# Gate and up products of all feed-forward pairs with tokens stationary and 512 weight columns moving

## The chip, the cores and the metric

One core of one Trainium2 chip runs the whole kernel. The metric is the time of one execution in device microseconds (us), as the median of several runs. TensorE multiplies: one operand (128 x 128) is loaded and stands still, the other moves through it column by column, and the sums land in PSUM, eight banks of 512 fp32 columns. ScalarE and VectorE do the elementwise work, GpSimd a few small steps, and SyncE (SP) issues the weight transfers. Each engine takes its instructions in the written order and waits on semaphores. Both levels of TensorE's clock, 2.4 and 1.2 GHz, appear in the profile as a granted clock of 1.00 and 0.50.

## The reference, cut to what matters

256 tokens of width 1024 go through two small networks one after the other. Four mixers and six feed-forward stages alternate; the mixers (a gated recurrence, attention with relative bias, a short convolution, and sparse attention over a shared key and value table) are not touched here. A feed-forward stage is this, with `d_ff` = 2816 in all six:

```python
def swiglu(h, w13, w2):
    g, u = jnp.split(h @ w13, 2, axis=-1)
    return ((jax.nn.silu(g) * u) @ w2).astype(h.dtype)
...
        h = h + swiglu(rms_norm(h, norm_ffn[layer]), ffn_w13[layer], ffn_w2[layer])
```

The last four stages add half of the product instead of all of it. All numbers are fp32.

## The kernel before

**Precision.** The matmuls take operands of the type fp32r, and the kernel splits each fp32 operand into a high part (a rounded copy, made by ScalarE) and a low part (the rest, made by VectorE by subtraction), and each product is three matmuls: high x high, high x low, low x high. For a chunk of weights (1 MB, 128 x 2048 in SBUF) that is `split` on ScalarE (line 614, writes `whi`) and `split` on VectorE (line 1042, writes `wlo`). For the normalised tokens it is `x_high` and `x_low`; for the hidden values it is `high_part` and `low_part`.

**Stages.** `PHASES` runs hgrn, ffn0, moba, ffn1, final, ffn2, conv, ffn3, kv, ffn4, nsa, ffn5. At a feed-forward stage's start the tokens lie normalised and turned (feature on partitions, `xhi` and `xlo`, 8 blocks of 128 features by 256 tokens). There are 11 pairs; pair i holds 256 gate columns and 256 up columns of the first weight matrix, and 256 rows of the second one, the down matrix.

**Two forms of the gate and up product.** `across` (line 1563) holds weights stationary and moves 256 tokens: 48 matmuls for gate or for up, and the result has hidden features on partitions, as the down product needs it. `along` (line 1576) holds a tile of 128 tokens stationary and moves 512 columns, gate and up side by side: 24 matmuls for a tile, 48 for both, and the result has tokens on partitions. `along` first runs through eight blocks with high tokens times high and low weights, and asks for its second half of the weights at the fifth block (`if k % 4 == 0: parts.append(weights(...))`); then come eight matmuls with low tokens, and `between` is called after three of these. Only the first pair uses `along` (banks 0 and 1); its hidden values are turned back by `hidden_turn` (line 1678), two 128 x 128 transposes for each tile into bank 6. Pairs 1 to 10 use `across`, gate in bank 4 and up in bank 5.

**Order on TensorE** (`ffn`, line 1658): first pair along, tile 0 and tile 1; turn 0; gate of pair 1; turn 1; up of pair 1; down product of pair 0; then in turn gate of pair i+1, down of pair i, up of pair i+1. `down` (line 1662) takes 12 matmuls of 512 columns for a token tile and sums in banks 0 to 3. At the end the down products of pairs 9 and 10 come tile by tile, and the first turn of the next stage's tokens (`turn`) stands near the end of the last one.

**Order on ScalarE and VectorE.** `activate` (line 679) is silu of the gate, `multiply` (line 1115) its product with up. For pairs 1 to 10 each is one instruction of 512 columns. In the first pair it is one for each tile, and the splits of pair 1's two chunks stand ahead of the first and ahead of the second: `split(name, "g", 1)`, silu of tile 0, `split(name, "u", 1)`, silu of tile 1, `split(name, "d", 0)`. At the stage's end VectorE splits the next stage's first chunk ahead of `multiply` and `low_part` of pair 10; behind these stand `add` (line 1124, into the residual `h`) and `normalise` (line 1065) for the next stage.

**Buffers.** Raw weights have a ring of 3 chunks: SP (`load`, line 486) may load chunk n when chunk n-3 has been split in both parts. Split weights have a ring of 4: ScalarE may split chunk s when chunk s-4 has been used by TensorE (`chunk_used`).

Of the kernel before, what the change touches and what calls it, by code (L numbers as in the profile page):

```python
# [71 lines left out]
def constants():  # L72
# [12 lines left out]
    for tt in range(TT):  # L85
# [24 lines left out]
MIXERS = ["hgrn", "moba", "conv", "nsa"]  # L110
BY_TILE = [(name, kind) for name in PHASES for kind in
           {"hgrn": (), "final": (), "moba": ("first", "v"), "kv": ("first", "win"), "nsa": ("first", "q")}.get(name, ("first",))]


class Chunks:
# [23 lines left out]
    def plan(self):  # L139
        for name in PHASES:  # L140
# [6 lines left out]
            elif name.startswith("ffn"):  # L147
                self.add(name, "first", 0, transfers=2)
                self.add(name, "first", 1, transfers=2)
                self.add(name, "g", 1)  # L150
                self.add(name, "u", 1)
                self.add(name, "d", 0)
                for i in range(2, PAIRS):
                    self.add(name, "g", i)
                    if i < PAIRS - 1:
                        self.add(name, "d", i - 1)
                    self.add(name, "u", i)
                self.add(name, "d", PAIRS - 2)
# [49 lines left out]
def build(nc, w, out):  # L208

    with ExitStack() as ctx:  # L210
# [272 lines left out]
        def _(sp):  # L483
# [41 lines left out]
            def ffn(name):  # L525
                up, down = ffn_up[int(name[3:])], ffn_down[int(name[3:])]
                pair = up.rearrange("(k p) (two n) -> p k two n", p=P, two=2)
                for n in range(2):
                    load(pair[:, 4 * n:4 * n + 4, :, 0:CW], name, "first", n)
                load(columns(up, CW), name, "g", 1)  # L530
                load(columns(up, F_FF + CW), name, "u", 1)
                load(down_rows(down, 0), name, "d", 0)
                for i in range(2, PAIRS):
                    load(columns(up, i * CW), name, "g", i)
                    if i < PAIRS - 1:
                        load(down_rows(down, (i - 1) * CW), name, "d", i - 1)
                    load(columns(up, F_FF + i * CW), name, "u", i)
                load(down_rows(down, (PAIRS - 2) * CW), name, "d", PAIRS - 2)
                load(down_rows(down, (PAIRS - 1) * CW), name, "d", PAIRS - 1)
# [71 lines left out]
        def _(act):  # L611
# [63 lines left out]
            def ffn(name):  # L675
                base = at.hids
                at.hids += PAIRS + 1

                def activate(i):
                    if i == PAIRS - 1 or i >= 1:  # L680
                        act.wait_ge(chunk_used, chunks.number[name, "g", i] + 1)
                        act.wait_ge(hid_ready, base + i + 1)
                    act.activation(silu[:], by_two(ps[:, 4, :]), ACT.Silu).then_inc(silu_ready, 1)  # L683

                def high_part(i):
                    if i == 1:
                        act.wait_ge(chunk_used, chunks.number[name, "d", 0] + 1)
                    act.wait_ge(hid_ready, base + i + 2)
                    act.activation(xhi[:, 0:2, :] if i == PAIRS - 1 else hhi[:], hid[:], ACT.Copy).then_inc(hhi_ready, 1)  # L689

                split(name, "g", 1)
                for t in range(TT):
                    if t == 1:
                        split(name, "u", 1)
                    wait_tile(t, name, "first")
                    act.activation(silu[:, t, :], ps[:, t, 0:CW], ACT.Silu).then_inc(silu_ready, 1)
                split(name, "d", 0)
                for i in range(1, PAIRS - 1):
                    split(name, "g", i + 1)
                    activate(i)  # L700
                    if i == 1:
                        act.wait_ge(hid_turned, 2 * FFNS.index(name) + 2)
                        act.activation(hhi[:], by_two(ps[:, 6, :]), ACT.Copy).then_inc(hhi_ready, 1)
                    if i < PAIRS - 2:
                        split(name, "d", i)
                    else:
                        split(name, "u", i + 1)
                    high_part(i)
                    if i < PAIRS - 2:
                        split(name, "u", i + 1)  # L710
                split(name, "d", PAIRS - 2)
                activate(PAIRS - 1)
                split(name, "d", PAIRS - 1)
                after = FOLLOWS.get(name)
# [317 lines left out]
        def _(dve):  # L1032
# [76 lines left out]
            def ffn(name):  # L1109
                alpha = 1.0 if name in ("ffn0", "ffn1") else 0.5  # L1110
                base = at.hids
                at.hids += PAIRS
                silus = FFNS.index(name) * (PAIRS + 1)

                def multiply(i):
                    dve.wait_ge(silu_ready, silus + 2 + i)
                    dve.wait_ge(chunk_used, chunks.number[name, "u", i] + 1)
                    dve.tensor_tensor(hid[:], silu[:], by_two(ps[:, 5, :]), ALU.mult).then_inc(hid_ready, 1)  # L1118

                def low_part(i, dst=hlo[:], high=hhi[:], src=hid[:]):  # L1120
                    dve.wait_ge(hhi_ready, base + i + 1)
                    dve.tensor_tensor(dst, src, high.bitcast(F32), ALU.subtract).then_inc(hlo_ready, 1)  # L1122
# [11 lines left out]
                for t in range(TT):  # L1134
# [922 lines left out]
```

## Time and profile before

| | us |
|---|---|
| median of 3 runs (lowest, highest) | 1731.88 (1731.41, 1732.63) |
| the profiled execution's own time | 1731.59 |
| its span in the profile | 1729.8 |
| TensorE busy with matmuls | 1686.8 |
| VectorE busy | 938.9 |
| ScalarE busy | 720.4 |
| mean granted TensorE clock | 0.989 |

The profile shows one execution. Matmuls overlap in TensorE's pipeline, so that the duration of one (some 0.28 us for 256 columns, 0.39 for 512) is longer than its slot, the distance from its start to that of the next; the slot is what counts in a dense stream. A row of the timeline that ends in x8 joins eight instructions; its second number then runs from the first one's start to the last one's end. A bracket at a row's end tells how long the engine was idle before it and what released it.

### The profile page before, as it was taken

What the parts mean: (1) busy time and instruction counts of PE and PEld (TensorE: products, weight loads), DVE (VectorE), ACT (ScalarE), POOL (GpSimd) and SP (SyncE); (2) the same over time, 40 slices, a digit from 0 to 9 for tenths busy, and PEclk for the clock granted to TensorE, in tenths of its full rate; (3) what the DMA queues carried; (4) which work ended last, traced back from release to release, by engine and by line L of the source; (5) the groups of instructions that cost most, each with busy time, mean ns of one, the idle gap of its engine ahead of it and who ended that gap; (6) DMA issues with size and microseconds to landing.
All of it is one profiled execution on the core that took longest, in us unless ns stands there. A gap on an engine that the chain in (4) does not pass through costs nothing.

```text
span 1729.8 us, 26204 instructions
## 1 busy us (share of the span) xinstructions
PE 1686.8 (98%) x11476; PEld 1535.9 (89%) x11484; DVE 938.9 (54%) x928; ACT 720.4 (42%) x822; POOL 58.8 (3%) x72
## 2 busy tenths in 40 slices
PE   8998999999899999999999999999999999999999
PEld 6987899989789998899989799998999987689998
DVE  5476545455554445645476654555454586754444
ACT  5404433443543434433353443435443334743432
POOL 0023000000000000000000000000000020000000
PEclk8999999999999999999999999999999998999999
DMA  9543555557436465545455465556654535036461
GB/s 289 188 75 120 183 171 198 168 179 235 146 107 215 155 218 171 196 169 204 162 185 193 156 207 185 193 178 193 215 191 175 176 121 171 2 120 213 155 218 74
DMA packets 221650, 297.16 MB, mean 172 GB/s; under 512 B 7403, under 2 KB 184767, under 8 KB 221536
## 3 DMA queue, kind: packets, MB, share of 16 engines
q1 hardware_dynamic: 215256, 284.39, 49.1%
q10 hardware_dynamic: 6280, 11.09, 2.8%
q8 instruction: 91, 1.49, 0.4%
q14 instruction: 23, 0.19, 0.0%
HBM read 291.27 MB, written 3.15 MB: 170 GB/s over the span
## 4 chain that ended last, share of the span: by engine, by line
PE 89%; DVE 5%; ACT 3%; DMA 2%; issue 1%; SPq 0%; ACTq 0%; DVEq 0%
PE ps L1672 20%; PE ps L1570 16%; PE ps L1573 16%; PE ps L1571 16%; PE ps L1592 3%; PE ps L1586 3%; PE ps L1587 3%; DVE wlo L1054 2%; PE ps L1625 2%; PE ps L1627 2%; PE ps L1626 2%; ACT whi L623 1%; DMA raw<-in_hgrn_w_out 1%; PE ps L1608 1%; PE ps L1950 1%
## 5 line engine op out<-in xcount | busy, mean ns | idle before, releaser
L1054 DVE TENSOR_TENSOR wlo<-raw,whi 128x2048 fp32r<-128x2048 f32 (+2 forms) x270 | 602.5, 2251 | 240.0 <-ACT whi L623 239.4
L1570 PE MATMUL ps<-xhi,whi 128*128 128x256 f32 x2432 | 599.4, 284 | 2.8 <-DVE xlo L1080 2.8
L1571 PE MATMUL ps<-xhi,wlo 128*128 128x256 f32 x2432 | 598.2, 283 | 0.0
L623 ACT ACTIVATE whi<-raw 128x2048 fp32r<-128x2048 f32 (+1 forms) x265 | 498.0, 1900 | 105.7 <-DMA raw<-in_hgrn_w_out 40.6
L1570 PEld LDWEIGHTS ps<-xhi,whi 128*128 128x128 f32 x2432 | 467.7, 192 | 5.4 <-issue 3.3
L1571 PEld LDWEIGHTS ps<-xhi,wlo 128*128 128x128 f32 x2432 | 468.0, 192 | 2.2
L1573 PE MATMUL ps<-xlo,whi 128*128 128x256 f32 x2432 | 342.2, 283 | 0.0
L1573 PEld LDWEIGHTS ps<-xlo,whi 128*128 128x128 f32 x2432 | 314.5, 192 | 0.0
L689 ACT ACTIVATE hhi<-hid 128x512 fp32r<-128x512 f32 x54 | 34.1, 632 | 512.1 <-DVE hid L1118 461.1
L1118 DVE TENSOR_TENSOR hid<-silu,ps 128x512 f32<-128x512 f32 x60 | 41.3, 688 | 320.6 <-PE ps L1573 320.6
L1672 PE MATMUL ps<-whi,hhi 128*128 128x512 f32 x480 | 187.5, 391 | 0.0
L1672 PE MATMUL ps<-wlo,hhi 128*128 128x512 f32 x480 | 187.5, 391 | 0.0
L1672 PE MATMUL ps<-whi,hlo 128*128 128x512 f32 x480 | 186.7, 389 | 0.0
L1672 PEld LDWEIGHTS ps<-whi,hlo 128*128 128x128 f32 x480 | 90.1, 188 | 19.2
L1672 PEld LDWEIGHTS ps<-whi,hhi 128*128 128x128 f32 x480 | 90.4, 188 | 17.1
L1672 PEld LDWEIGHTS ps<-wlo,hhi 128*128 128x128 f32 x480 | 90.4, 188 | 16.5
L1586 PE MATMUL ps<-whi,xhi 128*128 128x512 f32 x208 | 81.4, 391 | 0.5 <-issue 0.3
L1587 PE MATMUL ps<-wlo,xhi 128*128 128x512 f32 x208 | 81.0, 390 | 0.0
L1122 DVE TENSOR_TENSOR hlo<-hid,hhi 128x512 fp32r<-128x512 f32 x54 | 37.4, 693 | 65.7 <-ACT hhi L689 65.7
L683 ACT ACTIVATE silu<-ps 128x512 f32<-128x512 f32 x60 | 36.0, 599 | 59.6 <-PE ps L1573 59.6
L1625 PE MATMUL ps<-whi,xhi 128*128 128x512 f32 x128 | 52.5, 410 | 4.2 <-DVE xlo L1264 2.1
L1592 PE MATMUL ps<-whi,xlo 128*128 128x512 f32 x208 | 53.8, 394 | 0.0
(221 smaller groups left out, 1334.7 us busy)
## 6 DMA issues: line engine op xcount, KB each, us to landing
raw<-in_ffn_w_gate_up SPq DMA_DIRECT2D x80, 1024.0 KB, 5.6
raw<-in_ffn_w SPq DMA_DIRECT2D x62, 1024.0 KB, 5.5
raw<-in_ffn_w_down SPq DMA_DIRECT2D x44, 1024.0 KB, 5.7
raw<-in_hgrn_w_in SPq DMA_DIRECT2D x16, 1024.0 KB, 5.7
raw<-in_moba_w_in SPq DMA_DIRECT2D x12, 1024.0 KB, 5.3
raw<-in_conv_w_in SPq DMA_DIRECT2D x10, 1024.0 KB, 5.2
raw<-in_ffn_w_gate_up SPq DMA_DIRECT2D x16, 512.0 KB, 5.0
raw<-in_kv_w SPq DMA_DIRECT2D x6, 1024.0 KB, 5.0
```

What stands on the lines that cost most here:

```text
L623: act.activation(whi[s % WRING][:, 0:width], raw[n % RING][:, 0:width], ACT.Copy).then_inc(split_hi, 1)
L1054: ins = dve.tensor_tensor(wlo[s % WRING][:, part], raw[n % RING][:, part], whi[s % WRING][:, part].bitcast(F32), ALU.subtract)
L1118: dve.tensor_tensor(hid[:], silu[:], by_two(ps[:, 5, :]), ALU.mult).then_inc(hid_ready, 1)
L1122: dve.tensor_tensor(dst, src, high.bitcast(F32), ALU.subtract).then_inc(hlo_ready, 1)
L1570: pe.matmul(out, hi[:, k, tile], xhi[:, k, :], start=k == 0, stop=False)
L1571: pe.matmul(out, lo[:, k, tile], xhi[:, k, :], start=False, stop=False)
L1573: mm = pe.matmul(out, hi[:, k, tile], xlo[:, k, :], start=False, stop=k == KT - 1)
L1586: pe.matmul(out, xhi[:, k, tile], hi[:, k % 4, :], start=k == 0, stop=False)
L1587: pe.matmul(out, xhi[:, k, tile], lo[:, k % 4, :], start=False, stop=False)
L1592: mm = pe.matmul(out, xlo[:, k, tile], parts[k // 4][0][:, k % 4, :], start=False, stop=k == KT - 1)
L1625: pe.matmul(out, xhi[:, kk, tile], hi[:, k, :], start=kk == 0, stop=False)
L1672: mm = pe.matmul(out, a[:, k, tile], b[:, k, part], start=first and k == 0 and n == 0, stop=last and k == 1 and n == 2, skip_group_check=True)
```

## The change

The chunks of gate and up columns are no longer loaded as 256 gate columns and 256 up columns over all 1024 features, but as two halves of 512 features with gate and up side by side (two transfers of 512 KB for each), as the first pair's were. All pairs run `along`: the first one in banks 0 and 1, the others in banks 4 and 5. Silu and multiply work on one token tile at a time; the hidden values of every pair are turned by `hidden_turn` into bank 6, and the high and low parts are taken from there. On TensorE, turn 0 of pair i stands inside the second tile's product, turn 1 between the two tiles of the down product of pair i-1. ScalarE and VectorE split the next pair's first half one pair ahead, and its second half behind both silus of the present pair. At the end of a stage the last down products are ordered anew.

```diff
 (order of chunks, the same on SP's side)
-                self.add(name, "g", 1)
-                self.add(name, "u", 1)
-                self.add(name, "d", 0)
...
+                for i in range(PAIRS):
+                    for n in range(2):
+                        self.add(name, pair_key(i), n, transfers=2)
+                    if i:
+                        self.add(name, "d", i - 1)
                 self.add(name, "d", PAIRS - 1)
 (ScalarE)
+                def activate(i, t):
+                    wait_tile(t, name, pair_key(i))
+                    if i:
+                        act.wait_ge(hid_ready, 2 * (base + i - 1) + t + 1)
+                    act.activation(silu[:, t, :], ps[:, (4 if i else 0) + t, 0:CW], ACT.Silu).then_inc(silu_ready, 1)
 
                 def high_part(i):
...
+                    if i and i < PAIRS - 1:
+                        act.wait_ge(chunk_used, chunks.number[name, "d", i - 1] + 1)
+                    act.wait_ge(hid_turned, 2 * (base + i + 1))
+                    act.activation(xhi[:, 0:2, :] if i == PAIRS - 1 else hhi[:], by_two(ps[:, 6, :]), ACT.Copy).then_inc(hhi_ready, 1)
...
+                split(name, pair_key(1), 0)
+                for i in range(PAIRS):
+                    for t in range(TT):
+                        activate(i, t)
+                    if i < PAIRS - 1:
+                        split(name, pair_key(i + 1), 1)
                         split(name, "d", i)
...
+                        high_part(i)
+                        if i < PAIRS - 2:
+                            split(name, pair_key(i + 2), 0)
+                        else:
+                            split(name, "d", PAIRS - 1)
                 if after:
                     split(after, "first", 0)
                 high_part(PAIRS - 1)
 (VectorE: the same order, with multiply(i, t) for activate and low_part for high_part)
+                def multiply(i, t):
+                    dve.wait_ge(silu_ready, 2 * (base + i) + t + 1)
+                    if i:
+                        dve.wait_ge(hid_turned, 2 * (base + i - 1) + t + 1)
+                    dve.tensor_tensor(hid[:, t, :], silu[:, t, :], ps[:, (4 if i else 0) + t, CW:2 * CW], ALU.mult).then_inc(hid_ready, 1)
...
                 if after:
                     split(after, "first", 0)
-                dve.wait_ge(hlo_ready, base + PAIRS - 1)
-                multiply(PAIRS - 1)
-                low_part(PAIRS - 1, xlo[:, 0:2, :], xhi[:, 0:2, :])
+                low_part(PAIRS - 1)
 (TensorE)
+                def hidden_turn(i, t):
+                    if t == 0 and i:
+                        pe.wait_ge(hlo_ready, base + i)
+                    pe.wait_ge(hid_ready, 2 * (base + i) + t + 1)
...
-                along(1, 1, name, "first")
-                hidden_turn(0)
-                across(4, name, "g", 1)
-                hidden_turn(1)
-                across(5, name, "u", 1)
...
+                along(1, 1, name, "first", between=lambda: hidden_turn(0, 0))
+                for i in range(1, PAIRS):
+                    along(4, 0, name, pair_key(i), between=None if i > 1 else lambda: hidden_turn(0, 1))
+                    along(5, 1, name, pair_key(i), between=lambda: hidden_turn(i, 0))
+                    if i < PAIRS - 1:
+                        pe.wait_ge(hlo_ready, base + i)
+                        down(0, i - 1, first=i == 1)
+                        hidden_turn(i, 1)
+                        used(down(1, i - 1, first=i == 1), name, "d", i - 1)
                 after = FOLLOWS.get(name)
...
+                pe.wait_ge(hlo_ready, base + PAIRS - 1)
+                down(0, PAIRS - 2)
+                hidden_turn(PAIRS - 1, 1)
+                down(1, PAIRS - 2, halves=(0,))
+                pe.wait_ge(hlo_ready, base + PAIRS)
+                down(0, PAIRS - 1, xhi, xlo, last=True)
+                used(down(1, PAIRS - 2, halves=(1,)), name, "d", PAIRS - 2)
+                between = None
+                if after and name != "ffn1":
+                    between = lambda: turn(after, 0)
+                used(down(1, PAIRS - 1, xhi, xlo, last=True, between=between), name, "d", PAIRS - 1)
```

## Rows read from the trace of the kernel before

**Rows 1.** Page: busy time, share of the span and instructions of TensorE and others.
```profile
PE 1686.8 (98%) x11476; PEld 1535.9 (89%) x11484; DVE 938.9 (54%) x928; ACT 720.4 (42%) x822; POOL 58.8 (3%) x72
```

**Rows 2.** Page: the chain that ended last, share by engine.
```profile
PE 89%; DVE 5%; ACT 3%; DMA 2%; issue 1%; SPq 0%; ACTq 0%; DVEq 0%
```

**Rows 3.** The chain in order of time: start us, us, what; two inner pairs.
```profile
244.21 5.47 PE ps L1672 x24
261.19 5.47 PE ps L1672 x24
```

**Rows 4.** Timeline, TensorE, an up product: start us, us of all, line, operation.
```profile
356.19 1.12 PE L1573 MATMUL ps<-xlo,whi 128*128 128x256 f32 x8
357.15 0.28 PE L1570 MATMUL ps<-xhi,whi 128*128 128x256 f32 x1
```

**Rows 5.** Timeline, TensorE, start of the first feed-forward stage.
```profile
198.46 0.39 PE L1586 MATMUL ps<-whi,xhi 128*128 128x512 f32 x1
...
203.91 0.38 PE L1681 MATMUL ps<-const,hid 128*128 128x128 f32 x2
215.85 0.40 PE L1672 MATMUL ps<-whi,hhi 128*128 128x512 f32 x1
```

**Rows 6.** Timeline, ScalarE and VectorE, same stage.
```profile
204.10 0.39 ACT L696 ACTIVATE silu<-ps 128x256 f32<-128x256 f32 x1 [0.63 <-PE ps L1592]
204.38 1.91 ACT L623 ACTIVATE whi<-raw 128x2048 fp32r<-128x2048 f32 x1
205.71 0.42 DVE L1137 TENSOR_TENSOR hid<-silu,ps 128x256 f32<-128x256 f32 x1
206.32 2.29 DVE L1054 TENSOR_TENSOR wlo<-raw,whi 128x2048 fp32r<-128x2048 f32 x1 [0.20 <-ACT whi L623]
```

**Rows 7.** Timeline, TensorE and VectorE, end of the first feed-forward stage.
```profile
371.19 0.39 PE L1672 MATMUL ps<-whi,hlo 128*128 128x512 f32 x1
...
372.07 0.50 PE L1672 MATMUL ps<-whi,xhi 128*128 128x512 f32 x1 [0.50 <-DVE xlo L1122]
372.41 0.40 PE L1672 MATMUL ps<-wlo,xhi 128*128 128x512 f32 x1
...
374.95 0.39 PE L1672 MATMUL ps<-whi,hhi 128*128 128x512 f32 x1
...
379.71 1.03 PE L1608 MATMUL ps<-const,xn 128*128 128x128 f32 x8
380.50 0.48 PE L1672 MATMUL ps<-whi,xhi 128*128 128x512 f32 x1
380.82 0.39 PE L1672 MATMUL ps<-wlo,xhi 128*128 128x512 f32 x1
...
371.33 0.69 DVE L1122 TENSOR_TENSOR xlo<-hid,xhi 128x512 fp32r<-128x512 f32 x1 [0.70 <-ACT xhi L689]
...
377.90 1.42 DVE L1073 SCALAR_TENSOR_TENSOR xn<-h,rstd,gain 128x512 f32<-128x512 f32 x2 [0.93 <-POOL rstd L992]
```

**Rows 8.** Page: transfers by source, KB each, us from issue to landing.
```profile
raw<-in_ffn_w_gate_up SPq DMA_DIRECT2D x16, 512.0 KB, 5.0
```

**Rows 9.** Waits of TensorE: us in total, times, longest; the seven over 2.0.
```profile
PE ps L1811 <- DVE nmax L1287: 4.0, 1, 4.0
...
PE ps L1625 <- DVE xlo L1379: 2.1, 1, 2.1
```

**Rows 10.** Windows: us; PE, PEld, DVE, ACT, POOL busy; granted clock; DMA share, GB/s.
```profile
156.00:158.00 2.00, 2.00 (x19) 2.00 (x20) 1.69 (x1) 0.73 (x2) 0.00 (x0) 1.00 0.00 0
...
958.00:960.00 2.00, 2.00 (x6) 1.52 (x6) 2.00 (x1) 0.00 (x0) 0.00 (x0) 0.50 1.05 344
```

**Rows 11.** Timeline, TensorE, behind the waits of 1.77 and 2.1 us.
```profile
155.90 0.46 PE L1790 MATMUL ps<-arena,xn 128*128 128x128 f32 x2 [1.77 <-ACT arena L741]
...
957.03 0.53 PE L1626 MATMUL ps<-wlo,xhi 128*128 128x512 f32 x1
...
960.67 0.39 PE L1626 MATMUL ps<-wlo,xhi 128*128 128x512 f32 x1
```

More of the change, by code:

```diff
@@ L110, with pair_key @@
 MIXERS = ["hgrn", "moba", "conv", "nsa"]
+def pair_key(i):
+    return f"pair{i}" if i else "first"
 BY_TILE = [(name, kind) for name in PHASES for kind in
-           {"hgrn": (), "final": (), "moba": ("first", "v"), "kv": ("first", "win"), "nsa": ("first", "q")}.get(name, ("first",))]
+           {"hgrn": (), "final": (), "moba": ("first", "v"), "kv": ("first", "win"), "nsa": ("first", "q"), "conv": ("first",)}
+           .get(name, [pair_key(i) for i in range(PAIRS)])]
 class Chunks:
@@ L527, in ffn @@
                 pair = up.rearrange("(k p) (two n) -> p k two n", p=P, two=2)
[L528 to L535, printed above, removed]
+                for i in range(PAIRS):
+                    for n in range(2):
+                        load(pair[:, 4 * n:4 * n + 4, :, i * CW:(i + 1) * CW], name, pair_key(i), n)
+                    if i:
                         load(down_rows(down, (i - 1) * CW), name, "d", i - 1)
-                    load(columns(up, F_FF + i * CW), name, "u", i)
-                load(down_rows(down, (PAIRS - 2) * CW), name, "d", PAIRS - 2)
                 load(down_rows(down, (PAIRS - 1) * CW), name, "d", PAIRS - 1)
@@ L691, in ffn @@
[L691 to L704, printed above, removed]
-                        split(name, "d", i)
[L706 to L710, printed above, removed]
@@ L1110, in ffn, with low_part @@
                 alpha = 1.0 if name in ("ffn0", "ffn1") else 0.5
[L1111 to L1120, printed above, removed]
+                base = FFNS.index(name) * PAIRS
+                after = FOLLOWS.get(name)
+                def multiply(i, t):
+                    dve.wait_ge(silu_ready, 2 * (base + i) + t + 1)
+                    if i:
+                        dve.wait_ge(hid_turned, 2 * (base + i - 1) + t + 1)
+                    dve.tensor_tensor(hid[:, t, :], silu[:, t, :], ps[:, (4 if i else 0) + t, CW:2 * CW], ALU.mult).then_inc(hid_ready, 1)
+                def low_part(i):
                     dve.wait_ge(hhi_ready, base + i + 1)
-                    dve.tensor_tensor(dst, src, high.bitcast(F32), ALU.subtract).then_inc(hlo_ready, 1)
+                    dst, high = (xlo[:, 0:2, :], xhi[:, 0:2, :]) if i == PAIRS - 1 else (hlo[:], hhi[:])
+                    dve.tensor_tensor(dst, by_two(ps[:, 6, :]), high.bitcast(F32), ALU.subtract).then_inc(hlo_ready, 1)
                 def add(t):
@@ L1658, in ffn, with down @@
             def ffn(name):
-                silus = FFNS.index(name) * (PAIRS + 1)
-                hids = FFNS.index(name) * PAIRS
-                def down(t, i, high=hhi, low=hlo, first=False, last=False, between=None):
+                base = FFNS.index(name) * PAIRS
+                def down(t, i, high=hhi, low=hlo, first=False, last=False, between=None, halves=(0, 1)):
                     hi, lo = weights(name, "d", i, k=2)
                     tile = slice(t * P, (t + 1) * P)
-                    for half in range(2):
+                    for half in halves:
                         out = ps[:, 2 * t + half, :]
@@ L1701, in ffn @@
-                pe.wait_ge(silu_ready, silus + PAIRS)
-                across(4, name, "g", PAIRS - 1)
-                pe.wait_ge(hid_ready, silus + PAIRS)
-                across(5, name, "u", PAIRS - 1)
-                after = FOLLOWS.get(name)
-                for t in range(TT):
-                    pe.wait_ge(hlo_ready, hids + PAIRS - 1)
-                    mm = down(t, PAIRS - 2)
-                    if t == 1:
-                        used(mm, name, "d", PAIRS - 2)
-                    pe.wait_ge(hlo_ready, hids + PAIRS)
-                    between = None
-                    if t == 1 and after and name != "ffn1":
-                        between = lambda: turn(after, 0)
-                    mm = down(t, PAIRS - 1, xhi, xlo, last=True, between=between)
```

67 lines of the change are left out of this document (14 added, 53 removed).

## Prediction

> **What bounds the kernel now.** I read the page's busy times first, then the chain of waits, then the feed-forward stages piece by piece. TensorE is busy for 1686.8 of the 1729.8 us [rows 1], and 89% of the chain that ended last is TensorE's own work, against 5% VectorE and 3% ScalarE [rows 2]. So a microsecond taken off TensorE's stream counts, and a microsecond for which TensorE waits counts as well. The chain shows the feed-forward stage as a beat: the down product of one pair starts 16.98 us after that of the pair before, and all inner pairs of the six stages repeat that figure [rows 3]. The reader should see that this beat is nothing but matmuls: 48 moving 256 tokens for gate, 48 for up, 24 moving 512 columns for down, with no wait between.
>
> **The change, part by part.**
>
> Products. A 256-token matmul takes a slot of 0.120 us (eight in 0.96 us, from the start of the first to the start of the next form) [rows 4]. A 512-column matmul with tokens stationary stands already in the first pair: 24 of them from 198.46 to 203.91, 5.45 us, 0.227 each [rows 5]. Old: 96 x 0.120 = 11.52 us for a pair. New: 2 x 5.45 = 10.90 us. Saved 0.62 us, for 10 pairs in 6 stages 37.2 us.
>
> Transposes. The new product has tokens on partitions, so each of pairs 1 to 10 gets two turns of two transposes, which only the first pair had. Their slot is shown: from 203.91 to 215.85 stand two turns and the 96 matmuls of pair 1, 11.94 - 11.52 = 0.42 us [rows 5]. 60 pairs: 25.2 us. There, a 256-token matmul follows; after a longer turn a 512-column matmul follows, eight transposes take 0.79 us and the next matmul starts only 0.32 us later instead of 0.23 [rows 7], so two transposes would cost 0.20 + 0.09 = 0.29 us. I take the 0.21 of the same operation and keep 0.29 (+9.6 us in all) as the dear end. A cheaper end is the 0.20 without any tail (-1.2 us).
>
> So the inner pairs should run at 16.98 - 0.62 + 0.42 = 16.78 us and give back 12.0 us, if nothing stalls in them. Their cover: call E the end of the second token tile's gate and up product. Silu of that tile now waits for E, and so does everything queued behind it on ScalarE: the split of the next pair's second half, the split of the down weights, the high part. VectorE's product stands ahead of the same splits. Silu and product end about 1.0 us after E (0.19 + 0.39 + 0.42, [rows 5, 6]), and the turn that needs them is behind 2.7 us of down product. The split chain for the next pair's second half (ScalarE 1.91, VectorE 2.29 [rows 6]) ends 4.75 us after E, and TensorE asks for it after 5.7 us of down products and turn plus 8 matmuls (1.8 us), at 7.5 us. 2.7 us of slack: no stall. ScalarE has three splits, two silus and one high part in a beat, about 7 us of 16.8; VectorE some 8.5. Transfers carry the same bytes; a chunk in two transfers of 512 KB, as the first pair has them, lands in 5.0 us [rows 8], their buffers come free 7 us and more before they are needed, and SP's two issues in place of one are hidden by that.
>
> Start of a stage. Here that cover is missing. After the first pair no down product follows; TensorE goes straight into pair 1, whose second weight half is wanted after 8 matmuls, at E + 1.82 us. Before, ScalarE split pair 1's two chunks ahead of and between the two silus; now the second split stands behind the silu that waits for E. Summed from rows: silu starts E + 0.19 (203.91 to 204.10) [rows 5, 6], the next ScalarE instruction 0.28 later (204.38), it takes 1.91, VectorE starts 0.03 later (206.32), takes 2.29 [rows 6], and TensorE starts 0.05 after VectorE's end (371.33 + 0.69 to 372.07) [rows 7]. That is E + 4.75. TensorE stands still for 2.93 us; the first matmul after a stall has a slot of 0.34 instead of 0.23 [rows 7], so 3.04 us a stage, 18.2 us for six. What comes next there (down weights, high part, low part of pair 0, split of pair 2) I followed to the turn of pair 1: its product is ready some 0.2 us ahead.
>
> End of a stage. Before, the low part of the last pair came too late by 0.65 us (371.42, the end of the slot of the matmul at 371.19, to 372.07), queued behind the split for the next stage [rows 7]. Now silu and product of the last tile, then that split, then the low part follow E on VectorE: E + 0.19 + 0.28 + 1.91 + 0.03 + 2.29, then 0.69 for the low part: E + 5.4. TensorE has 12 down matmuls, a turn and 6 more to do, to E + 4.3. Stall 1.05, so 0.4 more than before. Then one half of a down product was moved ahead of the last pair's first tile. The first turn of the next stage stands behind normalising: in the run before it was ready 4.42 us after the tile's down product ended (374.95, normalised at 377.90 + 1.42), and 21 matmuls hid it (379.71) [rows 7]. Now 15 are left, 3.4 us, so the turn waits 1.0 us. Together 1.4 us for four stages; the second stage, where warming matmuls and another normalising stand at that place, I put at 0.8, the last, with no stage behind it, at 0.3. Sum 6.7 us.
>
> Clock. Idle TensorE can lose its clock. Of the waits in the trace seven are over 2.0 us (4.0 down to 2.1 [rows 9]), and each was followed by a stretch in which the granted clock was 0.50; the one behind the last 2.1 us stands in [rows 10]. After 1.77 us it stayed 1.00 [rows 10, 11]. One of 2.1 us stands just ahead of dense 512-column matmuls: from 957.03 to 960.67 nine of them took 3.64 us where 9 x 0.227 = 2.04, so 1.6 us were lost [rows 11]. The stall at a stage's start is about 2.8 us of idle array (its last matmul ends inside the 2.93). Seven of seven would say six falls; but most of the seven lie in thin stretches, while here both sides are dense. The cost lies between 0 and 9.6 us; I take four falls, 6.4 us. In a sentence by itself: the Trainium skill (TensorE: Matmul & The Clock Gate, Part 1: The HAM clock gate) says the gate's window is free-running, so that the moment of a change varies from run to run, which this trace alone cannot show and which would make the number of falls vary too.
>
> Sum against the profiled execution's own 1731.6 us (span 1729.8 and 1.8 around it; the median of the runs is 0.3 above it): -37.2 + 25.2 + 18.2 + 6.7 + 6.4 = +19.3, so **1751 us**.
>
> **The rivals.**
> First, **the other side: the first pair's weights are in time**. If the second split were done within 1.82 us of E, the inner pairs decide: 1731.6 - 12.0 + 6.7 = 1726, or 1720 if the end of the stage costs nothing either. For it speaks that the old order shows no wait in this place; against it, that ScalarE and VectorE take instructions in the written order, and that 1.91 + 2.29 alone exceed 1.82.
> Second, **stalls, but the clock holds**: 1731.6 + 12.9 = 1744.5. For it speaks the 1.77 us wait after which the clock stayed; against it, that none over 2.0 us was survived.
> Third, **turns dearer, or more falls**: with 0.29 us a turn, 1751 + 9.6 = 1760; with six falls 1754.
> Fourth, **no gain in moving 512**. The Trainium skill (TensorE: Matmul & The Clock Gate, Part 2, Back-to-back issue gap) gives a gap of N / 2.4 + 2.5 ns: an estimate from that page is 109 ns for 256 and 216 ns for 512 columns, hence 10.5 against 10.4 us a pair, and turns that cost more than they bring. By it the inner pairs would lose 0.3 us each, and the time would be near 1781. The rows as a mechanism: if each matmul had no fixed cost beside its columns, halving their number would give nothing, and the pairs would cost the turns alone, 1731.6 + 25.2 + 31.3 = 1788. The trace disagrees: 0.120 and 0.227 [rows 4, 5], a fixed 13 ns on each.
>
> **How the numbers follow.** Forecast (stalls with two to six falls, 1748 to 1754) 0.58; clock holds or falls once (1744 to 1747) 0.15; dearer turns or longer slow stretches (1754 to 1762) 0.16; first rival 0.09, of which 0.06 ends clearly faster and 0.03 mixes a smaller stall with the gain and comes out near no change; fourth 0.02. A measurement of this kernel can tell 0.2%, 3.5 us, from no change. That gives slower 0.91, same 0.03, faster 0.06. The range takes in the second rival and most of the third: 1742 to 1761.
>
> **What would show it.** In the profile of the changed kernel: a distance of 16.8 us between down products of inner pairs; six waits of TensorE of about 2.8 us, released by VectorE's weight split, 1.8 us into pair 1; granted clock 0.50 behind some of them; at five stage ends two waits of about 1 us, one released by the low part and one by normalising. It is wrong if the inner beat is not 16.8 (turns or matmuls mis-sized), or if the waits at the start are shorter than 2 us (an order of queues that I misread).

## The result, and the profile after

The changed kernel takes 1755.0 us (median of 4 runs, 1753.5 to 1756.3) beside 1732.3 us for the kernel before: ratio 1.0129, with a 95% interval of 1.0117 to 1.0141. It is slower by 22.7 us; 1751 had been predicted, within 1742 to 1761. The profiled execution took 1753.5 us, its span 1751.7, against 1731.6 and 1729.8 before.

The page of the changed kernel, busy times, chain shares and the weight transfers:

```profile
PE 1686.6 (96%) x8836; PEld 1407.5 (80%) x8844; DVE 943.6 (54%) x988; ACT 728.6 (42%) x882; POOL 59.2 (3%) x72
...
PE 87%; DVE 6%; ACT 4%; DMA 2%; issue 1%; POOL 0%; SPq 0%; ACTq 0%; DVEq 0%; POOLq 0%
...
raw<-in_ffn_w_gate_up SPq DMA_DIRECT2D x176, 512.0 KB, 4.8
```

TensorE has a quarter fewer instructions than in [rows 1], yet the same busy time to 0.2 us: what it saved on matmuls, it spent on turns and on matmuls at the lower clock. Its share of the span fell from 98% to 96%: the 22 us by which the span grew are time in which it stands still. The transfers land as fast as in [rows 8], although there are now 176 of this size.

Where it waits, longest totals (engine, line, what it waited for: us in total, times, longest); the first three lines are of the changed kernel, the last is of the kernel before:

```profile
PE ps L1561 <- DVE wlo L1038: 17.5, 7, 2.9
...
PE ps L1583 <- DVE xn L1057: 4.6, 6, 3.5
PE ps L1646 <- DVE xlo L1107: 4.4, 5, 0.9
...
PE ps L1672 <- DVE xlo L1122: 2.5, 5, 0.5
```

The first line is new. L1561 is the high x high matmul of `along`, L1038 VectorE's weight split. Six of the seven waits are 2.86 to 2.88 us, one at each stage's start. The third line is the low part at a stage's end; before (the last line), it cost 2.5 us in five waits of 0.5. The second is the first turn of the next stage's tokens; its 3.5 lies at the kernel's start and has nothing to do with the change.

**A stage's start.** Timelines of the changed kernel, first feed-forward stage: TensorE, then ScalarE, then VectorE (start us, us, what, idle time before and its releaser). Before, the same place is [rows 5, 6].

```profile
203.79 0.39 PE L1561 MATMUL ps<-whi,xhi 128*128 128x512 f32 x1
...
205.40 0.39 PE L1562 MATMUL ps<-wlo,xhi 128*128 128x512 f32 x1
208.65 0.47 PE L1561 MATMUL ps<-whi,xhi 128*128 128x512 f32 x1 [2.86 <-DVE wlo L1038]
...
203.99 0.38 ACT L679 ACTIVATE silu<-ps 128x256 f32<-128x256 f32 x1 [2.68 <-PE ps L1567]
204.27 3.70 ACT L619 ACTIVATE whi<-raw 128x2048 fp32r<-128x2048 f32 x2
...
204.41 0.42 DVE L1102 TENSOR_TENSOR hid<-silu,ps 128x256 f32<-128x256 f32 x1 [2.14 <-ACT silu L679]
206.21 4.49 DVE L1038 TENSOR_TENSOR wlo<-raw,whi 128x2048 fp32r<-128x2048 f32 x2 [1.38 <-ACT whi L619]
```

Read it as a chain. The first pair ends at 203.79 (the prediction's E). ScalarE had been idle for 2.68 us, waiting for that to run its silu; only then does it start the split that TensorE will need (the first half of the joined row at 204.27), VectorE follows at 206.21, and TensorE, which ran out of weights after eight matmuls, goes on at 208.65. That is E + 4.86; 4.75 was predicted.

**The clock behind the wait.** Windows of the changed kernel (us; busy times of PE, PEld, DVE, ACT, POOL; granted clock; DMA share, GB/s): five around the first stage's wait, and the one behind the third stage's.

```profile
206.00:208.00 2.00, 0.00 (x0) 0.00 (x0) 1.79 (x1) 1.97 (x2) 0.00 (x0) 1.00 0.36 128
208.00:210.00 2.00, 1.35 (x5) 1.19 (x6) 2.00 (x2) 0.00 (x0) 0.00 (x0) 0.91 0.15 26
210.00:212.00 2.00, 2.00 (x6) 1.53 (x5) 0.70 (x1) 0.00 (x0) 0.00 (x0) 0.50 0.92 271
212.00:214.00 2.00, 2.00 (x9) 1.53 (x9) 0.10 (x1) 0.73 (x2) 0.00 (x0) 0.74 1.13 358
214.00:216.00 2.00, 2.00 (x10) 1.69 (x9) 0.89 (x2) 1.94 (x2) 0.00 (x0) 1.00 0.79 305
...
720.00:722.00 2.00, 2.00 (x11) 1.61 (x10) 1.63 (x1) 0.00 (x0) 0.00 (x0) 1.00 0.72 190
```

The clock is still 1.00 while TensorE stands idle, and falls to 0.50 a microsecond after it has gone back to work (in the other four stages that lost it, 0.2 to 1.0 us after): from 210 to 212 the window holds six matmuls, where it holds eleven behind the third stage's wait. Five of the six waits were followed by such a stretch, the third stage's was not, though it was as long (2.88 us).

**An inner pair and a stage's end.** The chain in order of time (start us, us, what), changed kernel, two inner pairs of the first stage and one of the fourth; then TensorE and VectorE at the end of the first stage, which in the kernel before is [rows 7].

```profile
236.89 2.73 PE ps L1646 x12
239.84 2.73 PE ps L1646 x12
253.70 2.73 PE ps L1646 x12
...
1019.39 2.73 PE ps L1646 x12
1022.33 2.77 PE ps L1646 x12
1036.23 2.75 PE ps L1646 x12
```
```profile
375.49 0.40 PE L1646 MATMUL ps<-whi,hlo 128*128 128x512 f32 x1
376.75 0.51 PE L1646 MATMUL ps<-whi,xhi 128*128 128x512 f32 x1 [0.86 <-DVE xlo L1107]
...
382.76 0.39 PE L1646 MATMUL ps<-whi,xlo 128*128 128x512 f32 x1
383.34 1.32 PE L1583 MATMUL ps<-const,xn 128*128 128x128 f32 x8 [0.20 <-DVE xn L1057]
384.42 0.48 PE L1646 MATMUL ps<-whi,xhi 128*128 128x512 f32 x1
...
376.01 0.68 DVE L1107 TENSOR_TENSOR xlo<-ps,xhi 128x512 fp32r<-128x512 f32 x1
...
382.54 1.42 DVE L1057 SCALAR_TENSOR_TENSOR xn<-h,rstd,gain 128x512 f32<-128x512 f32 x2 [0.93 <-POOL rstd L976]
```

The beat is 16.81 to 16.87 us (253.70 - 236.89 = 16.81; 1036.23 - 1019.39 = 16.84), down from 16.98 [rows 3]. Over the nine beats of a stage it averages 16.83 in four stages and 16.87 in the other two.

**Where the 22 us went.** The positions of TensorE's matmuls, the same points in both profiles, give this. A stage's start runs from the first matmul of its first pair to its first down product (23.74 us on average before; 28.14 to 28.17 in five stages after, 27.07 in the third); then come nine beats (152.82 before, 151.46 to 151.80 after); its end runs from there to the next stage's first matmul (12.6 us before, 13.8 to 13.9 after). The wait and the clock are told apart by the second run below, pair 1 by the first run's starts.

| six stages together, us | predicted | profile |
|---|---|---|
| wait at the start | +18.2 | +18.3 |
| clock behind it | +6.4 | +8.2 |
| third stage's pair 1, begun later | 0 | +0.5 |
| pair 1's product and its first turn | -2.5 | -1.6 |
| nine inner beats | -10.8 | -7.4 |
| end of a stage, with pair 10's second turn | +8.0 | +6.6 |
| outside the feed-forward stages | 0 | -2.6 |
| sum | +19.3 | +22.0 |

The prediction's -12.0 for products and turns stands here in three lines: pair 1's product and one turn in each start (6 x (0.21 - 0.62)), nine pairs in the beats (54 x (0.42 - 0.62)), and one turn in each end (6 x 0.21, beside the 6.7). Most of the third stage's 0.5 us lies at the first pair's turn, which the change has moved forward, into the second tile's product: there alone it waits for VectorE's product of the first tile, in the two runs that follow and the fourth as well.

```profile
713.28 0.44 PE L1657 MATMUL ps<-const,hid 128*128 128x128 f32 x2 [0.16 <-DVE hid L1102]
```

The row "outside" I take for no effect of the change: the mixers have waits of their own, and in the profiles of these kernels the rest of the span, without the stages, lies between 552 and 559 us. So below I compare stages, from the profiles, beside the timed ratios: the sum of all stages (with the key and value part that stands between the fourth and the fifth) is 1172.2 us before and 1196.8 after.

### The profile page after: what moved, and what is told of

The parts are those of the page before. It is cut to its first block, busy times and chain, and to the rows that moved or that the text cites. A ratio compares the mean times of both kernels' runs of the same rounds, so it can differ in the third digit from the quotient of the medians.

```text
span 1751.7 us, 21560 instructions
## 1 busy us (share of the span) xinstructions
PE 1686.6 (96%) x8836; PEld 1407.5 (80%) x8844; DVE 943.6 (54%) x988; ACT 728.6 (42%) x882; POOL 59.2 (3%) x72
## 4 chain that ended last, share of the span: by engine, by line
PE 87%; DVE 6%; ACT 4%; DMA 2%; issue 1%; POOL 0%; SPq 0%; ACTq 0%; DVEq 0%; POOLq 0%
PE ps L1646 19%; PE ps L1567 15%; PE ps L1561 15%; PE ps L1562 15%; PE ps L1545 3%; PE ps L1548 3%; PE ps L1546 3%; DVE wlo L1038 2%; ACT whi L619 2%; PE ps L1600 2%; PE ps L1602 2%; PE ps L1601 2%; PE ps L1657 2%; DMA raw<-in_hgrn_w_out 1%; PE ps L1583 1%
## 5 line engine op out<-in xcount | busy, mean ns | idle before, releaser
L1038 DVE TENSOR_TENSOR wlo<-raw,whi 128x2048 fp32r<-128x2048 f32 (+2 forms) x270 | 601.9, 2250 | 256.2 <-ACT whi L619 255.8
L1561 PE MATMUL ps<-whi,xhi 128*128 128x512 f32 x1168 | 458.4, 392 | 17.6 <-DVE wlo L1038 17.5
L1562 PE MATMUL ps<-wlo,xhi 128*128 128x512 f32 x1168 | 458.1, 392 | 0.0
L1567 PE MATMUL ps<-whi,xlo 128*128 128x512 f32 x1168 | 311.2, 399 | 0.0
L1561 PEld LDWEIGHTS ps<-whi,xhi 128*128 128x128 f32 x1168 | 220.6, 189 | 66.4 <-issue 20.5
L1562 PEld LDWEIGHTS ps<-wlo,xhi 128*128 128x128 f32 x1168 | 221.0, 189 | 46.0
L1545 PE MATMUL ps<-xhi,whi 128*128 128x256 f32 x512 | 126.0, 284 | 2.9 <-DVE xlo L1064 2.9
L1546 PE MATMUL ps<-xhi,wlo 128*128 128x256 f32 x512 | 125.6, 283 | 0.0
L1545 PEld LDWEIGHTS ps<-xhi,whi 128*128 128x128 f32 x512 | 98.2, 192 | 3.4 <-issue 3.4
L1546 PEld LDWEIGHTS ps<-xhi,wlo 128*128 128x128 f32 x512 | 98.2, 192 | 0.1
L1548 PE MATMUL ps<-xlo,whi 128*128 128x256 f32 x512 | 71.9, 283 | 0.0
```

Of the source, the lines that this page charges most:

```text
L1038: ins = dve.tensor_tensor(wlo[s % WRING][:, part], raw[n % RING][:, part], whi[s % WRING][:, part].bitcast(F32), ALU.subtract)
L1545: pe.matmul(out, hi[:, k, tile], xhi[:, k, :], start=k == 0, stop=False)
L1546: pe.matmul(out, lo[:, k, tile], xhi[:, k, :], start=False, stop=False)
L1548: mm = pe.matmul(out, hi[:, k, tile], xlo[:, k, :], start=False, stop=k == KT - 1)
L1561: pe.matmul(out, xhi[:, k, tile], hi[:, k % 4, :], start=k == 0, stop=False)
L1562: pe.matmul(out, xhi[:, k, tile], lo[:, k % 4, :], start=False, stop=False)
```

## The experiments

My theory: the loss is one missing cover (pair 1's second weight half is split too late) and the half clock behind it; the product's new form as such is a small gain, most of which the turns eat. The rivals: the new form is dearer throughout; the clock falls come from something else than the wait; or the order of the queues alone costs the time. Each ratio below is to the kernel before as it was run again beside that group of runs: 1732.6 us (17 runs) for the first four, 1731.4 (25 runs) for the last three.

**Split between the silus.** The changed kernel, but ScalarE and VectorE split pair 1's second half between their steps for tile 0 and tile 1 of the first pair, as the old order did.

```diff
 (ScalarE; VectorE the same around multiply)
                     for t in range(TT):
                         activate(i, t)
+                        if i == 0 and t == 0:
+                            split(name, pair_key(1), 1)
                     if i < PAIRS - 1:
-                        split(name, pair_key(i + 1), 1)
+                        if i:
+                            split(name, pair_key(i + 1), 1)
```

> The changed kernel with one order undone: at a stage's start the second weight half of pair 1 is split (high and low) between the silus of tile 0 and tile 1, as the kernel before did, instead of behind both. Theory (the six waits at the stages' starts come from that order): waits of 2.88 us released by the weight split vanish, 6 x 3.0 = 18 us, and with them the five stretches at half clock behind them, 5 x 1.6 = 8 us: 1755 - 26 = 1729 us, a little faster than before (ratio about 0.998). Rival 1 (TensorE waits there for something else too, a transfer or the down weights): the wait only moves, and the time stays over 1745. Rival 2 (the clock falls do not hang on these waits): 1755 - 18 = 1737.

Measured: 1729.8 us (12 runs), ratio to the kernel before 0.9984 (0.9973 to 0.9995). One line, moved on two engines, gave back the whole loss. The waits of this kernel's TensorE:

```profile
PE ps L1652 <- DVE xlo L1110: 4.4, 5, 0.9
...
PE ps L1589 <- DVE xn L1060: 3.5, 6, 2.4
```

The six waits for the weight split are gone, those at a stage's end are unchanged. A stage's start takes 23.4 to 23.5 us in five stages, 0.3 less than before the change (23.9 in the third), and the clock stays at 1.00 from 206 to 212 us:

```profile
206.00:208.00 2.00, 2.00 (x11) 1.64 (x10) 0.89 (x2) 2.00 (x2) 0.00 (x0) 1.00 0.99 318
208.00:210.00 2.00, 2.00 (x11) 1.65 (x10) 2.00 (x2) 0.01 (x1) 0.00 (x0) 1.00 0.76 305
210.00:212.00 2.00, 2.00 (x12) 1.58 (x11) 0.40 (x2) 0.00 (x0) 0.00 (x0) 1.00 0.28 79
```

So the falls belong to the waits. The stages sum to 1170.5 us: without the stall the new form is 1.7 us ahead of the old one in all, where the prediction's terms leave 5.3 (12.0 less the 6.7 of the stage ends).

**Matmuls in the wait.** The changed kernel with 12 matmuls on zeros (`keep_warm`) ahead of the late weights. The wait stays; only TensorE isn't idle in it.

```diff
                     wait_high(name, t, k)
+                    if warm and k == 4:
+                        keep_warm(warm)
...
-                    along(4, 0, ..., between=None if i > 1 else lambda: hidden_turn(0, 1))
+                    along(4, 0, ..., between=None if i > 1 else lambda: hidden_turn(0, 1), warm=12 if i == 1 else 0)
```

> The changed kernel, its waits left, but with 12 warming matmuls on zeros (512 columns, about 2.6 us) put into each of the six waits at the stages' starts, just ahead of the wait for the weights. The wait for VectorE stays as long. Theory (idle time costs the clock, and the clock costs 1.6 us a fall on top of the wait): no half clock behind these waits, 1755 - 5 x 1.6 = 1747 us. Rival (the granted clock behind the wait is not due to the idle time, or the slow stretch is hidden): 1755, no change.

Measured: 1749.1 us (4 runs), ratio 1.0102 (1.0087 to 1.0116). Its TensorE in the first stage, and the window behind:

```profile
204.72 2.54 PE L1578 MATMUL ps<-zero 128*128 128x512 bf16 x11
207.42 0.50 PE L1563 MATMUL ps<-whi,xhi 128*128 128x512 f32 x1 [0.16 <-DVE wlo L1038]
...
208.00:210.00 2.00, 2.00 (x10) 1.63 (x9) 1.57 (x1) 0.00 (x0) 0.00 (x0) 1.00 0.70 193
```

The trace holds 11 of the 12 matmuls. The clock is 1.00 behind the wait in all six stages. A stage's start took 26.49 to 26.55 us in five of them, 3.05 over the run before this one, which is the bare wait, and 1.6 under the 28.15 of the changed kernel, which is the fall. That is how the two lines of the table above were told apart. The third stage took 27.02, as against 27.07 in the changed kernel: it had no fall to lose. Filling the hole with matmuls recovers 5.9 of the 22.7 us, where 8 were expected; the weights are no earlier for it.

**Turns twice.** The first run's kernel, but every turn of pairs 1 to 10 is done twice: 240 more transposes.

```diff
-                    for k in range(2):
-                        mm = pe.transpose(...)
+                    for _ in range(2 if i else 1):
+                        for k in range(2):
+                            mm = pe.transpose(...)
```

> As e1_split_between, with each turn of pairs 1 to 10 made twice (four transposes for two; the second pair of transposes writes the same values over). 240 transposes more. Theory (a transpose costs its slot of 0.10 us on TensorE, nothing hides it): 24 us over e1_split_between, so near 1753, and inner pairs 0.4 us longer. Rival 1 (each costs its whole duration of 0.27 us): 65 us over it, 1794. Rival 2 (they are hidden beside weight loads): under 5 us over it.

Measured: 1752.9 us (4 runs), ratio 1.0119 (1.0105 to 1.0132), 23.1 more than the first run's kernel. The chain of this kernel:

```profile
249.26 2.72 PE ps L1652 x12
...
266.54 2.73 PE ps L1652 x12
```

The beat is 17.28 where it was 16.84 to 16.87: the four further transposes cost 0.41 to 0.45 us, some 0.105 each, and nothing hides them. By the medians it is 23.1 / 240 = 0.096. At that price the 240 transposes of the change's own turns would be worth about 25 us, as the prediction had it. The beat says more: 16.83 or 16.87 less 16.36 (16.98 - 0.62) leaves 0.47 to 0.51 us for its two turns, 28 to 30 us for all 120. What the prediction's sum had left out, and kept for its dear end alone, stands in the changed kernel's TensorE timeline:

```profile
239.46 0.39 PE L1657 MATMUL ps<-const,hid 128*128 128x128 f32 x2
239.60 0.48 PE L1646 MATMUL ps<-whi,hhi 128*128 128x512 f32 x1
239.92 0.39 PE L1646 MATMUL ps<-wlo,hhi 128*128 128x512 f32 x1
```

From the turn's start to the second matmul behind it are 0.46 us, 0.23 more than one slot of 0.227: the 512-column matmul right behind a turn has a slot of 0.32. That tail is paid once for each turn: behind eight transposes the slot is 0.32 as well [rows 7].

**The stage's end in halves.** The first run's kernel, but VectorE splits the next stage's first chunk in two halves, one on either side of pair 10's low part.

```diff
                 if after:
-                    split(after, "first", 0)
+                    split(after, "first", 0, parts=(0,))
                 low_part(PAIRS - 1)
+                if after:
+                    split(after, "first", 0, parts=(1,))
```

> As e1_split_between, with VectorE's split of the next stage's first chunk cut in two halves, one ahead of and one behind the low part of the last pair. Theory (at a stage's end the low part stands behind that split and TensorE waits 0.86 us for it): the wait shrinks to about 0.2 us in five stages, 0.75 + the slow first matmul stays, so 3.5 us under e1_split_between, near 1725.5. Rival (the next stage's normalising is late anyway and takes the gain back): same as e1_split_between within 1 us.

Measured: 1722.3 us (5 runs), ratio 0.9945 (0.993 to 0.996). The wait for the low part has left the list of waits, and the end of a stage went from 13.85 to 13.0 us in four stages. In the stages the gain over the first run is 4.8 us (1170.5 to 1165.7), above the 3.5 expected; the medians differ by 7.6. What they have beyond the stages I put down to the mixers, where the same wait keeps or loses the clock from one execution to another (see the last section); no run here shows that it is this. Its first stage's end:

```profile
373.85 0.40 PE L1654 MATMUL ps<-whi,hlo 128*128 128x512 f32 x1
374.27 0.50 PE L1654 MATMUL ps<-whi,xhi 128*128 128x512 f32 x1
...
380.30 0.39 PE L1654 MATMUL ps<-whi,xlo 128*128 128x512 f32 x1
380.89 1.32 PE L1591 MATMUL ps<-const,xn 128*128 128x128 f32 x8 [0.20 <-DVE xn L1060]
```

Between 373.85 and 374.27 there is now a slot of 0.42 instead of 1.26, and the turn waits as long as before (0.36 us between the end of the slot at 380.30 and 380.89).

**The end ordered anew.** The first run's kernel with the end rebuilt for its new work: the last turn stands in the middle of tile 0's down product of pair 9, high and low part stand ahead of the next stage's splits, these are cut in halves around add and normalise, and the down product of pair 9's tile 1 comes whole behind that of pair 10's tile 0.

```diff
 (ScalarE)
+                high_part(PAIRS - 1)
                 if after:
                     split(after, "first", 0)
-                high_part(PAIRS - 1)
...
 (VectorE)
-                if after:
-                    split(after, "first", 0)
                 low_part(PAIRS - 1)
...
-                split(after, "first", 1, parts=(0,))
+                split(after, "first", 0, parts=(0,))
                 add(0)
-                split(after, "first", 1, parts=(1,))
+                split(after, "first", 0, parts=(1,))
+                split(after, "first", 1, parts=(0,))
                 normalise("final" if name == "ffn1" else after, 0)
+                split(after, "first", 1, parts=(1,))
 (TensorE)
-                down(0, PAIRS - 2)
+                down(0, PAIRS - 2, halves=(0,))
                 hidden_turn(PAIRS - 1, 1)
-                down(1, PAIRS - 2, halves=(0,))
+                down(0, PAIRS - 2, halves=(1,))
                 pe.wait_ge(hlo_ready, base + PAIRS)
                 down(0, PAIRS - 1, xhi, xlo, last=True)
-                used(down(1, PAIRS - 2, halves=(1,)), name, "d", PAIRS - 2)
+                used(down(1, PAIRS - 2), name, "d", PAIRS - 2)
```

> As e1_split_between, with the end of a stage ordered anew: the last turn stands in the middle of the first tile's down product, ScalarE's high part and VectorE's low part of the last pair come ahead of the next stage's splits, those are cut in halves around the additions, and the whole second tile of pair 9 stands again behind the first tile of pair 10 (21 matmuls instead of 15 ahead of the next stage's first turn). Theory (the changed kernel's stage ends pay twice, 0.86 us for the low part and about 0.6 for the turn behind normalising): the low part's wait shrinks to 0.2 and the turn finds its tokens ready, 4 x 0.6 = 2.5 us under e4_end_in_halves, near 1719.5. Rival (VectorE has no room for the splits there, and the weights of the next stage come late): 1722 or more, with waits at the next stage's start.

Measured: 1721.5 us (8 runs), ratio 0.9943 (0.9924 to 0.9962). The end takes 12.7 us, 0.3 a stage better than with the split in halves alone, where 0.6 was expected: the turn still spends 0.3 us on the second half of the tokens, and the low part still comes 0.2 us late (a slot of 0.42 at the same place). In the stages that is 0.7 us in all, where 2.5 were expected. By the medians it is level with the run before: its median is the lowest of this study, but not clear of that one.

**The old kernel with the late split.** The kernel before, but pair 1's up columns are split behind both silus, as the change has it.

```diff
 (ScalarE; VectorE the same around its products)
                 for t in range(TT):
-                    if t == 1:
-                        split(name, "u", 1)
                     wait_tile(t, name, "first")
                     act.activation(silu[:, t, :], ps[:, t, 0:CW], ACT.Silu).then_inc(silu_ready, 1)
+                split(name, "u", 1)
                 split(name, "d", 0)
```

> The kernel before, with only the order of the splits taken over from the change: pair 1's second chunk (up weights) is split behind both silus of the first pair. Theory (the order alone costs nothing; it is the cover behind it that the change took away): the chunk is ready 4.75 us after the first pair's end and the gate product with two turns reaches 6.2 us, so no wait and no change: 1732.5 within 1 us. Rival (the late split itself starves the stage, whatever product follows): six waits of 1 us and more, 1739 and above.

Measured: 1731.6 us (12 runs), ratio 1.0005 (0.9994 to 1.0016); stages 1172.2 us, as before. The order by itself costs nothing. In the old form the chunk split late is the up columns. First feed-forward stage of this kernel, TensorE, then VectorE:

```profile
204.25 0.38 PE L1681 MATMUL ps<-const,hid 128*128 128x128 f32 x2
...
210.36 0.36 PE L1570 MATMUL ps<-xhi,whi 128*128 128x256 f32 x1
...
206.66 6.70 DVE L1053 TENSOR_TENSOR wlo<-raw,whi 128x2048 fp32r<-128x2048 f32 x3 [1.38 <-ACT whi L623]
```

TensorE asks for the up columns only when the 48 gate matmuls and both turns are through, at 210.36, E + 6.1 us. They were ready some 2.29 us after 206.66 (the first of the three joined splits), at E + 4.7. The new form wants its second half at E + 1.8. The same queue order, with another consumer, is the loss.

**The old kernel with the end in halves.** The kernel before with the edit of the fourth run.

```diff
                 if after:
-                    split(after, "first", 0)
+                    split(after, "first", 0, parts=(0,))
                 dve.wait_ge(hlo_ready, base + PAIRS - 1)
                 multiply(PAIRS - 1)
                 low_part(PAIRS - 1, xlo[:, 0:2, :], xhi[:, 0:2, :])
+                if after:
+                    split(after, "first", 0, parts=(1,))
```

> The kernel before, with the edit of e4_end_in_halves put to it: VectorE's split of the next stage's first chunk in halves around multiply and low part of the last pair. It tells what of e4_end_in_halves is the new product's and what the stage end's. Theory: the waits of 0.5 us idle (0.65 us lost, 0.76 with the slow first matmul) for the low part vanish in five stages, 5 x 0.76 = 3.8 us: 1729 us; e4_end_in_halves, at 1722, stays ahead of it by 4 to 8 us, from the inner pairs (54 x 0.16 = 8.6). Rival (all of the gain of e4_end_in_halves over before came from the stage ends): 1723.

Measured: 1725.8 us (12 runs), ratio 0.9965 (0.9953 to 0.9978). A stage is 0.82 us shorter (first stage 189.18 to 188.37). So most of what the fourth run won over the kernel before is open to the old form as well. With the same edit in both, the new form is ahead by 2.4 us in the stages (1168.1 against 1165.7); by the medians it is 3.5 (1725.8 against 1722.3), with intervals of the ratios that overlap a little. 4 to 8 were expected: the inner beats do give 7.6, but a stage's end stays 1.2 us longer in the new form (13.0 against 11.8), which has pair 10's second turn and the wait for normalising in it.

## Why the prediction was right, step by step

**Start of a stage: right.** The chain E, silu, ScalarE's split, VectorE's split, TensorE came out as summed, at E + 4.86 instead of 4.75, and six waits of 2.86 to 2.88 us stood where 2.8 of idle array had been named. The wait's price, 3.04 us a stage, measured 3.05 when the clock was kept out of it. The rival that the weights would be in time fell for the reason given: queues run in written order.

**Clock: right in kind, short in number.** Each fall cost 1.6 us as taken from [rows 11]; there were five, not four, 8.2 us in place of 6.4. The rival in which the clock holds is out, and the run with matmuls in the wait shows what it would have given: 1749 by the median, against 1744.5 worked out for it, since it shares the mis-sized beat (3.4 us). What spoke against that rival, that none over 2.0 us was survived, held for the trace before alone: the clock survived the third stage's wait, and others of 2.4 and 3.6 us in the mixers (last section). In a sentence by itself: the Trainium skill (TensorE: Matmul & The Clock Gate, Part 1: The HAM clock gate) says the gate's window is free-running, so that the moment of a change varies; by that rule equal waits may end differently, and the trace agrees with one of six spared at 2.88 us, but no run here shows that this is the cause.

**Inner beat: the term that was mis-sized.** Forecast 16.78, measured 16.83 or 16.87; the products saved 0.62 a pair as forecast, but a turn costs 0.23 to 0.25 where I took 0.21. I had taken the price of a turn that is followed by a 256-token matmul; the dear end, 0.29, was the price behind a long turn, with its tail of 0.09. The tail was real (a slot of 0.32 behind a turn), the transposes inside it cheaper. It cost 3.4 us over 54 beats, and was inside the range kept.

**End of a stage: right in mechanism, one size too large.** The low part's stall measured 1.03 (375.72, the end of the slot at 375.49, to 376.75) against 1.05; the prediction's own terms, E + 5.39 and E + 4.30, give 1.09. The turn's wait was over-sized (its 4.42 us is 4.37 by [rows 7], which hardly matters): 0.35 us ahead of it (382.99 to 383.34) and 0.29 inside it (eight transposes and their tail 1.08 instead of 0.79), 0.63 instead of 1.0. I had let the turn wait for all of normalising; that is two instructions, and the first four transposes need only the first half's output. With pair 10's turn the four stages with a usual end lost 1.2 to 1.3 us where 1.6 was taken: 0.38 for the low part, 0.63 for the turn, 0.23 for the turn of pair 10. The last lost 0.56 and the second about 1.1, where 0.5 and 1.0 stood.

**No gain in moving 512: out.** The fixed part of a matmul showed: the same columns in half as many matmuls made the beat shorter in spite of four transposes. The Trainium skill (TensorE: Matmul & The Clock Gate, Part 2, Back-to-back issue gap) gives the prediction's formula, N / 2.4 + 2.5 ns, as the gap of an isolated matmul; by an estimate from it this beat would lengthen by 0.3 us, and the trace disagrees, for it shortened by 0.11 to 0.15.

The total fell 4 us short of the measured median: the beat (3.4), the clock (1.8), the third stage's turn (0.5) and pair 1 (0.9) are over the forecast, the stage ends (1.4) and the mixers (2.6) under it, and the median of the changed kernel lies 1.5 above its profiled execution, not 0.3. So errors of 6.6 us one way met 4.0 the other; as far as the mixers go, which the prediction put at nothing, that is luck.

## What to carry to other kernels

When a product changes its form, work out anew when each operand is first asked for, and what lies ahead of its producer in that engine's queue: the order that hides a split in one form can uncover it in the other, and one moved line was worth 25 us here. A change of form on a bound engine is worth its saved slots less what it adds on the same engine, and here some three quarters of 37 us went to the turns before any wait was counted. At a stage's end, put what the bound engine needs next ahead of work for the next stage; cutting one 2.3 us instruction in two was worth 4.8 us in the stages (4.1 in the old form), twice the 2.4 that the new form is ahead with that cut in both.

## What the runs showed of the hardware that I had not expected

Six waits of the same length, between the same dense matmuls, were followed by the lower clock five times and spared once. During the waits the granted clock still read 1.00; it fell after the work had begun again (0.91, then 0.50, then 0.74 in the windows above). Twelve matmuls on zeros in the hole kept it at 1.00 in all six stages.

Nor does a wait's length alone decide in the mixers, whose matmuls are the same in all these kernels. Windows behind one and the same wait (columns as above), 3.7 us long in the kernel before, then 3.6 us in the first run:

```profile
142.00:144.00 2.00, 2.00 (x11) 2.00 (x10) 0.00 (x0) 1.05 (x4) 0.00 (x0) 0.50 0.52 203
...
142.00:144.00 2.00, 2.00 (x20) 2.00 (x20) 0.77 (x2) 1.24 (x5) 0.76 (x1) 1.00 0.30 117
```

A wait of 2.4 us in the changed kernel, up to 968.33, kept 1.00 as well, where one of 2.1 at the same place in the kernel before did not [rows 10]. So a count of falls can only be forecast with a spread.

The inner beat, averaged over a stage, has two values, 16.83 (with single beats from 16.81 to 16.85) and 16.87 (with all beats alike but for the first), and the stages that have the one or the other differ from kernel to kernel: the fourth and fifth stage have 16.87 in the changed kernel, the first, fourth and sixth in that of the first run. The difference sits in the matmuls behind the turns (2.77 us for twelve at 1022.33, 2.73 at 239.84). No run here tells where it comes from.
